# First expert's rows completed and rounded by halves, the picks of row numbers moved behind the first products, and four weight chunks rounded ahead of the row numbers

## The diff under test

The lists of three engines are put in another order between the router and the first item's products. On TensorE the rows of the first expert are completed in two halves, the first with a semaphore of its own (`first_half`); a filler of two matmuls is left out; the gate picks and the picks of row numbers (`slots`) come behind products 0, 1 and 3 where they came before product 0 and behind products 0 and 1. On ScalarE chunks 4 and 5 are rounded before the row numbers of item 0, and chunk 2 before the last transposed half; the fourth exponential and the Silu table come behind the gate seed. On VectorE chunk 2 is subtracted before the last choice, the first half of the rows within the softmax, and chunks 4 and 5 before the fourth one-hot matrix; the item counts come earlier.

```diff
@@ -276,6 +276,7 @@
         gathered = sem("gathered")
         scattered = sem("scattered")
         xt_ps = sem("xt_ps")
+        first_half = sem("first_half")
         xt_hi = sem("xt_hi")
         xt_lo = sem("xt_lo")
         sig_done = sem("sig_done")
@@ -977,14 +978,11 @@
 
             top_exp(0)
             top_exp(1)
-            top_exp(2)
-            h2T_half(3)
             act.wait_ge(wout_ps, 2 * NT)
             first_split_hi(2)
-            top_exp(3)
+            h2T_half(3)
+            top_exp(2)
             first_split_hi(3)
-            a.activation(warm[:, :], eps[:, :], ACT.Silu)
-
 
             def index_parts(n, col):
 
@@ -1008,7 +1006,10 @@
                 index_rows(n, col)
 
             def rows_hi(n, half):
-                act.wait_ge(xt_ps, n)
+                if isinstance(n, int) and n == 1 and half == 0:
+                    act.wait_ge(first_half, 1)
+                else:
+                    act.wait_ge(xt_ps, n)
                 a.activation(XT[:, 0, 4 * half:4 * half + 4, :].rearrange("p k n -> p (k n)"),
                              ps[:, 6 + half, 0:4 * CAP], ACT.Copy).then_inc(xt_hi, 1)
 
@@ -1038,21 +1039,23 @@
                              bias=one[:, 0:1]).then_inc(up_seeded, 1)
 
             seed_gate(0)
+            top_exp(3)
+            a.activation(warm[:, :], eps[:, :], ACT.Silu)
             rows_hi(1, 0)
             rows_hi(1, 1)
+            first_split_hi(4)
+            act.wait_ge(rows_stored, 2 * NT * 16)
+            first_split_hi(5)
+            index(0, slice(0, 1))
             act.wait_ge(gateT_ps, 1)
             a.activation(gateT[:, :], ps[0:E, 3, :], ACT.Copy).then_inc(gateT_out, 1)
-            index(0, slice(0, 1))
             act.wait_ge(idx_ready, 1)
             act.wait_ge(gates_set, 1)
             index(1, slice(1, 2))
-            act.wait_ge(rows_stored, 2 * NT * 16)
-            first_split_hi(4)
             seed_up(0)
             act.wait_ge(gates_set, 2)
             act.wait_ge(idx_ready, 2)
             index(2, slice(2, 3))
-            first_split_hi(5)
             for c in (6, 7):
                 ex_split_hi(0, c)
             def gate_curve(used):
@@ -1397,7 +1400,14 @@
                                      imm_value=-3e38))
                 v.tensor_scalar(mask[:, c, :], repl[:, :], -3e38, None, ALU.is_equal).then_inc(mask_ready, 1)
 
-            def softmax(c0, c1):
+            def rows_lo(n, half):
+                dve.wait_ge(xt_hi, 2 * n + half - 1)
+                v.tensor_tensor(XT[:, 1, 4 * half:4 * half + 4, :].rearrange("p k n -> p (k n)"),
+                                ps[:, 6 + half, 0:4 * CAP],
+                                XT[:, 0, 4 * half:4 * half + 4, :].rearrange("p k n -> p (k n)").bitcast(F32),
+                                ALU.subtract).then_inc(xt_lo, 1)
+
+            def softmax(c0, c1, half):
 
                 dve.wait_ge(ex_done, c1)
                 dve.wait_ge(mask_ready, c1)
@@ -1410,6 +1420,8 @@
                     link(v.tensor_copy(feats[:, c0:c1, :, part], exs))
                     if part < 4:
                         link(v.tensor_tensor(exs, exs, feats[:, c0:c1, :, part], ALU.subtract))
+                    if part == 2:
+                        half()
 
             link(v.memset(m8x[:, :], 3e38))
             for n in range(4):
@@ -1444,9 +1456,10 @@
             h2_out(3)
 
             first_places(1, 3)
+            ex_split_lo(0, 2, first=True)
             choose(3)
             first_places(3, NT)
-            softmax(0, NT)
+            softmax(0, NT, lambda: rows_lo(1, 0))
 
             def serve(n):
 
@@ -1456,13 +1469,6 @@
                                 posx[:, :, bass.ds(e, 1)].to_broadcast([128, NT, CAP]),
                                 ALU.is_equal).then_inc(onehot_ready, 1)
 
-            def rows_lo(n, half):
-                dve.wait_ge(xt_hi, 2 * n + half - 1)
-                v.tensor_tensor(XT[:, 1, 4 * half:4 * half + 4, :].rearrange("p k n -> p (k n)"),
-                                ps[:, 6 + half, 0:4 * CAP],
-                                XT[:, 0, 4 * half:4 * half + 4, :].rearrange("p k n -> p (k n)").bitcast(F32),
-                                ALU.subtract).then_inc(xt_lo, 1)
-
             def hidden_lo(n):
                 dve.wait_ge(hidT_hi, n)
                 v.tensor_tensor(hidT[:, 1, :, :].rearrange("p (t k) n -> p t (k n)", t=2), ps[:, 6:8, 0:4 * CAP],
@@ -1470,11 +1476,7 @@
                                 ALU.subtract).then_inc(hidT_lo, 1)
 
             serve(0)
-            rows_lo(1, 0)
             rows_lo(1, 1)
-            dve.wait_ge(idx_done, 1)
-            serve(1)
-            ex_split_lo(0, 2, first=True)
             link(v.reduce_max(cmax[:, :], ps[:, 4, 128:160], AX.X))
             link(v.tensor_scalar(over[:, 0:PASSES - 1], passoff[:, 1:PASSES], cmax[:, 0:1], None, ALU.is_lt))
             link(v.tensor_reduce(npass[:, :], over[:, 0:PASSES - 1], AX.X, ALU.add))
@@ -1482,15 +1484,19 @@
             v.tensor_scalar(items_i[:, 1:2], npass[:, :], -1.0, None, ALU.add)
             v.tensor_scalar(items_i[:, 2:3], npass[:, :], -4.0, None, ALU.add)
             v.tensor_copy(items_i[:, 0:1], npass[:, :]).then_inc(items_ready, 1)
+            dve.wait_ge(idx_done, 1)
+            serve(1)
+            ex_split_lo(0, 3, first=True)
+            dve.wait_ge(items_ready, 1)
+            last_item = dve.value_load(items_i[0:1, 1:2], min_val=E - 1, max_val=E * PASSES - 1)
+
             dve.wait_ge(idx_done, 2)
             serve(2)
-            ex_split_lo(0, 3, first=True)
+            ex_split_lo(0, 4)
+            ex_split_lo(0, 5)
             dve.wait_ge(idx_done, 3)
             serve(3)
-            dve.wait_ge(items_ready, 1)
-            last_item = dve.value_load(items_i[0:1, 1:2], min_val=E - 1, max_val=E * PASSES - 1)
-
-            for c in range(4, 8):
+            for c in range(6, 8):
                 ex_split_lo(0, c)
 
             def half_hid(i, t):
@@ -1896,15 +1902,16 @@
                 last = mm(ps[:, bank, :], onesb[:, :], iota_all[:, 0:256].bitcast(BF16), start=True, stop=True)
             last.then_inc(bits_set, 1)
             pe.wait_ge(hot_ready, 2)
-            first_rows(1, 0, 6)
+            first_rows(1)
+            first_rows(2, 0, 4)
             places(3, NT)
             for d in range(NT):
                 last = mm(ps[:, 4, 128:128 + E], onesb[:, :], mask[:, d, :], start=(d == 0), stop=(d == NT - 1))
             last.then_inc(pos_ps, 1)
-            first_rows(1, 6, KD)
-            first_rows(2)
+            first_rows(2, 4, KD)
             pe.wait_ge(hot_ready, 3)
-            first_rows(3).then_inc(xt_ps, 1)
+            first_rows(3, 0, 4).then_inc(first_half, 1)
+            first_rows(3, 4, KD).then_inc(xt_ps, 1)
 
             def slots(n):
 
@@ -1944,28 +1951,32 @@
                                         start=(start and k == 0), stop=(stop and k == 1), seeded=(bank < 4))
                 return last
 
-            pe.wait_ge(onehot_ready, 1)
+            def gates_turned():
+
+                pe.wait_ge(onehot_ready, 1)
+                for c in range(NT):
+                    for part in range(2, 5):
+                        last = mm(ps[0:E, 3, c * 128:(c + 1) * 128], feats[:, c, :, part], identb[:, :],
+                                  start=(part == 2), stop=(part == 4))
+                last.then_inc(gateT_ps, 1)
+
             unread(1, 2)
-            for c in range(NT):
-                for part in range(2, 5):
-                    last = mm(ps[0:E, 3, c * 128:(c + 1) * 128], feats[:, c, :, part], identb[:, :],
-                              start=(part == 2), stop=(part == 4))
-            last.then_inc(gateT_ps, 1)
-            slots(0)
-            unread(2, 2)
             for c in range(4):
                 if c % 2 == 0:
                     pe.wait_ge(xt_lo, 1 + c // 2)
                 if c == 0:
                     pe.wait_ge(gate_seeded, 1)
-                if c == 2:
+                if c == 3:
                     pe.wait_ge(gateT_out, 1)
                     mm(ps[:, 3, :], onesb[:, :], iota_all[:, 0:256].bitcast(BF16), start=True,
                        stop=True).then_inc(bits_set, 1)
                 weigh(c, c, c, XT, 0, False, c == 3).then_inc(ex_used, 1)
                 if c < 2:
-                    slots(c + 1)
-                if c == 2:
+                    slots(c)
+                if c == 1:
+                    gates_turned()
+                if c == 3:
+                    slots(2)
                     pe.wait_ge(items_ready, 1)
                     last_item = pe.value_load(items_i[0:1, 1:2], min_val=E - 1, max_val=E * PASSES - 1)
             def place_sum(c, t):
```

## The computation

```python
x = x + merged @ w_out[l]
h2 = rmsnorm(x, g_ffn[l])
x = x + moe(h2, w_router[l], b_router[l], w_gate_up[l], b_gate_up[l], w_down[l], b_down[l])
...
logits = jnp.einsum('td,de->te', hf, w_router, ...) + b_router
top_vals, top_idx = lax.top_k(logits, TOP_K)
gate = jax.nn.softmax(top_vals, axis=-1)
...
def run_block(args):          # the rows of one expert
    xb, e = args
    gu = xb @ w_gate_up[e] + b_gate_up[e]
    return clamped_swiglu(gu) @ w_down[e] + b_down[e]
```

## Baseline

| What | Value |
|---|---|
| the profiled execution's own time | 1501.32 us |
| its span | 1499.6 us |
| TensorE matmul busy | 1485.6 us, 99% |
| VectorE busy | 1303.6 us, 87% |
| ScalarE busy | 1152.0 us, 77% |
| granted TensorE clock, as a share of full speed | 0.998 |
| TensorE on the chain that ended last | 95% of the span |
| `first_rows` of tiles 2 and 3 (L1868), 32 matmuls | 366.39 us, 3.74 us long |
| gate picks (L1951), 12 matmuls | 370.78 us, 0.86 us long |
| first expert product begins (chain of waits, L1610) | 372.29 us |
| products of item 0 that wait for the next item's rows begin (chain, L1610) | 396.34 us |
| rounding a chunk on ScalarE, mean | 1913 ns |
| subtracting on VectorE, mean | 2292 ns |

### Profiler output for the unedited kernel

One profiled execution on the slowest core, in us unless ns is written; L12 is line 12 of the kernel. 1 busy time (PEld: TensorE's weight loads), 2 busy tenths in 40 slices (PEclk: granted clock), 3 DMA queues, 4 the chain that ended last, 5 costly groups with the idle time before them and its releaser, 6 DMA issues.

```text
span 1499.6 us, 21698 instructions
## 1 busy us (share of the span) xinstructions
PE 1485.6 (99%) x7204; PEld 1226.4 (82%) x7204; DVE 1303.6 (87%) x1025; ACT 1152.0 (77%) x1262; POOL 440.6 (29%) x213
## 2 busy tenths in 40 slices
PE   9999999999999999999999999999999999999998
PEld 6888788888888888888888888888888888888885
DVE  5467598665999999999999999999999999999996
ACT  6355588244988888888888888888888888888883
POOL 1002245400332233333233332333333233223320
PEclk9999999999999999999999999999999999999999
DMA  7330001635999999999999999999999999999973
GB/s 254 120 113 28 1 1 58 214 141 214 405 369 385 383 377 381 386 371 377 384 369 389 379 373 376 381 376 380 379 371 375 385 380 375 383 380 376 386 278 134
DMA packets 130514, 456.90 MB, mean 305 GB/s; under 512 B 13909, under 2 KB 14429, under 8 KB 130484
## 3 DMA queue, kind: packets, MB, share of 16 engines
q1 hardware_dynamic: 118852, 435.19, 76.0%
q0 software_dynamic: 9216, 16.24, 4.4%
q10 hardware_dynamic: 2416, 5.07, 0.9%
HBM read 451.25 MB, written 22.54 MB: 316 GB/s over the span
## 4 chain that ended last, share of the span: by engine, by line
PE 95%; DVE 2%; ACT 1%; issue 1%; DMA 0%; DVEq 0%; ACTq 0%
PE ps L1610 28%; PE ps L1612 28%; PE ps L1611 28%; PE ps L1924 2%; PE ps L1932 2%; PE ps L1668 1%; PE ps L1715 1%; PE ps L1714 1%; PE ps L2059 1%; PE ps L1653 0%; DVE chunk_lo L1358 0%; PE ps L1844 0%; DVE pT_lo L1291 0%; DVE q_st L1274 0%; ACT probs L819 0%
## 5 line engine op out<-in xcount | busy, mean ns | idle before, releaser
L1358 DVE TENSOR_TENSOR chunk_lo<-chunk,chunk_hi 128x2048 fp32r<-128x2048 f32 x384 | 860.5, 2292 | 1.7 <-ACT chunk_hi L920 1.3
L945 ACT ACTIVATE chunk_hi<-chunk 128x2048 fp32r<-128x2048 f32 x378 | 719.7, 1913 | 72.6 <-PE ps L1612 72.6
L1610 PE MATMUL ps<-chunk_hi,XT 128*128 128x512 f32 x1024 | 404.7, 395 | 0.6 <-DVE XT L1461 0.6
L1612 PE MATMUL ps<-chunk_hi,XT 128*128 128x512 f32 x1024 | 399.1, 390 | 0.0
L1611 PE MATMUL ps<-chunk_lo,XT 128*128 128x512 f32 x1024 | 398.9, 390 | 0.0
L682 POOL DMA_INDIRECT sum_rows<-y,idx x31 | 141.0, 4549 | 464.4 <-ACT y L1075 359.3
L1612 PEld LDWEIGHTS ps<-chunk_hi,XT 128*128 128x128 f32 x1024 | 192.2, 188 | 40.4
L1610 PEld LDWEIGHTS ps<-chunk_hi,XT 128*128 128x128 f32 x1024 | 192.4, 188 | 39.0 <-DVE chunk_lo L1358 1.0
L1611 PEld LDWEIGHTS ps<-chunk_lo,XT 128*128 128x128 f32 x1024 | 192.5, 188 | 38.0
L1610 PE MATMUL ps<-chunk_hi,hidT 128*128 128x512 f32 x512 | 199.3, 389 | 0.0
L1612 PE MATMUL ps<-chunk_hi,hidT 128*128 128x512 f32 x512 | 199.2, 389 | 0.0
(11 more groups left out here) (282 smaller groups left out, 2010.8 us busy)
## 6 DMA issues: line engine op xcount, KB each, us to landing
chunk<-in_w_gate_up SPq DMA_DIRECT2D x256, 1024.0 KB, 11.1
chunk<-in_w_down SPq DMA_DIRECT2D x128, 1024.0 KB, 9.7
raw<-in_w_in SPq DMA_DIRECT2D x14, 1024.0 KB, 5.2
xs<-in_x SPq DMA_DIRECT2D x8, 512.0 KB, 5.9
w_out<-in_w_out SPq DMA_DIRECT2D x4, 1024.0 KB, 6.2
raw<-in_w_branch_a SPq DMA_DIRECT2D x2, 1024.0 KB, 5.6
raw<-in_w_branch_b SPq DMA_DIRECT2D x2, 1024.0 KB, 6.3
sum_rows<-xs ACTq DMA_DIRECT2D x4, 512.0 KB, 3.5
```

Of the source, the lines that this page charges most:

```text
L945: a.activation(chunk_hi[hi_slot(c, nxt)][:, :], chunk[c][:, :], ACT.Copy).then_inc(ex_hi, 1)
L1358: v.tensor_tensor(chunk_lo[c][:, :], chunk[c][:, :], chunk_hi[hi_slot(c, nxt, first)][:, :].bitcast(F32), ALU.subtract).then_inc(ex_lo, 1)
L1610: mm(dst, lhsT(0), rhs(0), start=start, stop=False, skip_group_check=seeded)
L1612: return mm(dst, lhsT(1), rhs(0), start=False, stop=stop, skip_group_check=seeded)
```

## Measured

The kernel needs nearly the same time, 0.2% more.

The change makes the kernel slower by a little: 1503.38 us median of 20 runs (1502.5 to 1507.37), beside 1500.97 us median of 20 runs of the kernel before (1500.32 to 1503.9). The ratio of the mean times is 1.002, with a 95% interval of 1.0014 to 1.0026. The medians are 2.41 us apart (ratio 1.0016); 0.84 us had been forecast.

What follows compares the result with a forecast made beforehand. TensorE was taken to bound the stretch; about 0.5 us would be left at product 3's end, but ScalarE's late start would delay the next rows' products, ending the kernel about 0.9 us later: 1502.2 us, range 1499.9 to 1503.3.

Steps and rivals of the forecast that it cites:

- The first expert product: On TensorE: the first product, now behind half of the rows, begins about 1.4 us earlier, near 370.9 instead of 372.3.
- The early wait: On TensorE before the first expert product: the 0.3 us wait for the first one-hot matrix falls away.
- The moved picks: On TensorE: gate picks and one row-number pick, together about 0.9 us, only move behind the first products; 0.5 us gain remains.
- ScalarE was to stand: ScalarE waits until about 383.6 us for item 2's row numbers, then ends rounding the next rows' first half at 396.4.
- VectorE's 0.68 us subtraction: On VectorE, after ScalarE's rounding of the next rows' first half: ends near 397.1 us, where it ended at 396.2.
- the forecast 397.2 us: On TensorE: it resumes with the next item's rows near 397.2 us instead of 396.3.
- The way to the other side: ScalarE's late start is absorbed; filler and both waits fall away, 0.45 + 0.3 + 0.6 us, giving 1500.0 us.

## Review

### Why the direction was right and the size wrong

The main cause of the measured 2.41 us is the place of one small pick; by the traces it holds a little more than half of the loss. The row numbers of item 2 are picked on TensorE behind product 3 instead of behind product 1. ScalarE, whose list holds them ahead of chunk 6, stands for them until 383.94 us, so chunk 6 is rounded from 385.14 us on, where it was from 382.44. VectorE, which subtracts the chunks behind it, begins at 387.07 us and reaches the next item's rows at 397.82 us instead of 395.53, and TensorE begins their products 2.29 us late, at 398.63 instead of 396.34. With the pick moved up behind product 2 and nothing else changed, the kernel took 1501.8 us, beside 1501.2 us for the kernel before. With the row numbers moved behind chunks 6 and 7 on ScalarE instead, it took 1502.05 us. In the kernel before, the late pick alone cost 4.34 us.

The traces of the two repairs are compared from the last router matmul on, which lies ahead of every edit. From there the products of the next rows begin after 32.56 us in the kernel before, 34.78 us in the changed one, and 33.62 and 33.56 us in the two repairs. So 1.2 of the 2.2 us are shown to hang on the late pick, and 1.0 us is left in both.

Point by point:

- The first expert product, behind half of the rows, was to begin about 1.4 us earlier. By the end of its first matmul it was 1.13 us earlier (371.39 against 372.52 us). Of this step the sign was right; the 1.4 us had counted the start in the chain of waits, where the old first matmul began only as the filler ended. The early wait, which was to fall away, did not: TensorE waited 0.34 us for a one-hot matrix before, and 0.59 us for VectorE's half of the rows after.
- The moved picks were to take back 0.9 us and leave 0.5 us at the end of product 3. There 0.12 us was left (383.67 against 383.79 us). From the end of the first matmul to the fourth pick of row numbers the new order took 1.22 us more (389.16 - 371.39 = 17.77 us, before 389.07 - 372.52 = 16.55 us), so by then nothing of the early start was left.
- ScalarE was to stand until about 383.6 us for the late pick and to have the first half of the next rows rounded at 396.4 us. It stood until 383.94 us and was done at 396.58 us. This part held.
- The step that failed is the next one, the sentence that VectorE's 0.68 us subtraction follows the rounding and ends near 397.1 us. It took ScalarE as the engine that comes last. VectorE came last: from chunk 6's rounding on it had four subtractions ahead of the rows, which took 10.82 us, and it began the rows at 397.82 us, 1.24 us after ScalarE had rounded them. With the 0.18 us by which the rounding came later than forecast, this is the 1.4 us by which the products began later than the forecast 397.2 us, and nearly all that the forecast of 0.84 us missed. The trace of the kernel before already showed it: there the first half was rounded at 394.0 us, and VectorE took it at 395.53 us. By an estimate from the rows, VectorE comes last only because two of its subtractions are stretched, from 2.28 us to 3.15 and 3.24 us, beside GpSimd's broadcasts: without these 1.8 us it would have been at the rows at 396.0 us, ahead of ScalarE.
- TensorE waited 0.36 us for the gathered rows, which the forecast had not counted. This is real and hides behind VectorE: with the gather started 1.1 us earlier the wait vanished, and the products of the next rows began no earlier, 34.81 us behind the last router matmul instead of 34.78.
- The way to the other side, that the late start would be absorbed, did not come. The delay reached the end nearly whole: 2.29 us at the products, 2.2 us at the end of the span.

The 1.0 us that is left lies, by the waits, with the late gather, which starts 2.9 us later than in the kernel before (16.69 against 13.83 us behind the last router matmul). It shows only where the pick is repaired: there ScalarE stands 1.7 us for the broadcast that follows the gather, and TensorE still waits 1.0 to 1.1 us ahead of the products of the next rows. The forecast had no term for it. The gather, too, is late through moved picks: with its row numbers taken ahead of the copy of the gate picks it started 1.1 us earlier. What an earlier gather together with an earlier pick would bring wasn't tried, so this share is argued and not shown.

### What to carry to other kernels

When a small product moves on one engine, look up on every other engine's list what stands behind its result; here a pick of about 0.1 us held up four chunk subtractions, because two lists had it ahead of the chunks. In a sum for a path that crosses engines, take the last of them by its own list: add up all that an engine has to do from the event that releases it, not only the last operation. And a start that is 1.1 us earlier is worth nothing if the list behind it ends at the same wait. Compare two executions from an event that lies ahead of the change: counted from the start of the span, the products with the pick behind product 2 begin 0.24 us later than in the old kernel; counted from the last router matmul, 1.06 us later.

### What the runs showed of the hardware that was not expected

In these traces a partition broadcast on GpSimd makes one VectorE instruction up to about 0.95 us longer. In the changed kernel's timeline (start us, length us, engine, line):

```profile
389.28 2.28 DVE L1361 TENSOR_TENSOR chunk_lo<-chunk,chunk_hi 128x2048 fp32r<-128x2048 f32 x1
...
389.97 2.75 POOL L644 PARTITION_BROADCAST bias_all<-bias_rows  x1 [6.67 <-DMA xg<-h_rows,idx]
...
392.59 3.30 POOL L651 PARTITION_BROADCAST bias_all<-bias_rows  x1
...
394.65 3.24 DVE L1361 TENSOR_TENSOR chunk_lo<-chunk,chunk_hi 128x2048 fp32r<-128x2048 f32 x1
...
476.57 1.29 POOL L644 PARTITION_BROADCAST bias_all<-bias_rows  x1 [8.32 <-ACT ps L1038]
...
476.70 3.17 DVE L1361 TENSOR_TENSOR chunk_lo<-chunk,chunk_hi 128x2048 fp32r<-128x2048 f32 x1
```

The subtraction at 389.28 us overlaps the broadcast from 389.97 us on and keeps its 2.28 us. The one that is running when a broadcast ends takes 3.24 us (the second broadcast ends at 395.89 us) or 3.17 us (end at 477.86 us). One that has only just begun loses less: the subtraction at 511.29 us, 0.65 us ahead of a broadcast's end, took 2.65 us, and the one at 580.48 us, 0.12 us ahead, took 2.28 us. The profile's spans on GpSimd are rough, so where the loss falls is known no better than that. Two such stretches are part of the 10.82 us, in both kernels' stretches alike (the longest subtraction was 3.247 us before), so they are no part of the difference; they are why four subtractions took more than four times 2.29 us, and why VectorE came last. The Trainium skill, "GPSIMD Engine Reference", section "Specifications", states that GpSimd's interfaces to SBUF are shared with VectorE, with contention for instructions with two SBUF inputs. The subtraction reads two such tiles, and the trace agrees that it can be slowed; the measured cost is about 0.95 us at the end of a broadcast, while the 1.6 us of overlap with the subtraction at 389.28 us cost nothing. Why the loss falls near the end no run here shows.

The second is the clock of TensorE. In the kernel with the earlier gather TensorE stood 2.80 us, and the granted clock was then half, 1.2 GHz, for about 6 us. The busy time by stretches of this kernel: the stretch and its length, then busy us and instructions of TensorE, its weight loads, VectorE, ScalarE and GpSimd, then the granted clock as a share of 2.4 GHz, the DMA share and GB/s:

```profile
398.00:400.00 2.00, 1.63 (x4) 1.34 (x5) 2.00 (x2) 2.00 (x3) 0.54 (x1) 0.50 1.00 399
400.00:402.00 2.00, 2.00 (x7) 1.52 (x6) 1.97 (x3) 2.00 (x2) 0.00 (x0) 0.50 1.04 416
402.00:404.00 2.00, 2.00 (x6) 1.60 (x5) 2.00 (x3) 1.19 (x6) 0.00 (x0) 0.50 0.56 219
404.00:406.00 2.00, 2.00 (x9) 1.60 (x8) 2.00 (x2) 1.87 (x1) 0.73 (x1) 0.90 0.52 74
```

Matmuls of 512 columns start 0.43 us apart in this stretch and 0.23 us apart at 2.4 GHz, so some 13 of them lose about 13 x 0.20 = 2.6 us. From the last router matmul on, this execution's span is 2.9 us longer than the changed kernel's, so this is nearly all of it. In the changed kernel's profiled execution the clock stayed at 1.00 after the 2.27 us stand; in the kernel before with the late pick it averaged 0.65 from 386 to 390 us, after a stand of 3.32 us. The Trainium skill, "TensorE: Matmul & The Clock Gate", section "Wait — 56ns, not 53.3ns?", gives 426.7 ns between starts at 512 columns for the lower clock and 215.7 ns for the higher; the trace agrees with the first (0.43 us) and lies somewhat over the second (0.23 us). The upper part of the changed kernel's times may come from such spells: of its seven runs above 1504 us, six have a mean granted clock of 0.996 or 0.997 and the one of 1507.37 us has 0.999, while the thirteen others have 0.998. This isn't shown, since only one execution has a trace; the median, at 0.998, is not one of them.
